# Reordering the first stretch of a two-block transformer kernel: buffers of the branch weights, norms by halves, places of copies and evacuations

## The chip, the core and the metric

One core of a Trainium2 chip. The metric is the device time of one execution of the whole program in microseconds (us); the program is launched once and computes both blocks. TensorE is called PE here, VectorE DVE, ScalarE ACT, GpSimd POOL and SyncE SP, as in the profile.

## What is computed

Input: 256 tokens of width 1024, all in f32. The reference runs two blocks one after the other.

The first block: a modulation vector is made from c; then h = x·(1+scale)+shift goes through one wide projection into q, k, v, z, xbc, dt and gate logits. The two branches, and the place where they meet:

```python
y_attn = diff_attention(q, k, v, lam, ...) @ w_attn_branch
y_ssd = mamba2_branch(z, xbc, dt_raw, ...) @ w_ssd_branch
g_attn, g_ssd = split(sigmoid(g_logits), 2)
mixed = (g_attn * y_attn + g_ssd * y_ssd) @ w_out
x = layer_norm(ALPHA * x + gate1 * mixed, ln1_g, ln1_b)
...
y_ffn = peer_ffn(h2, w_query, sub_keys, expert_u, expert_v)
```

diff_attention has 8 heads of two softmaxes each. mamba2_branch takes a causal convolution of 4 taps and a Silu of xbc, a scan with 32 heads in 4 groups (here one chunk of 256 tokens, so a matrix of decays per head from the running sum `cum` of dt·a), multiplies with silu(z), and normalises each of the 4 groups of 512 channels (a group norm with a weight). peer_ffn picks, for each token, 8 heads × 16 experts by product keys, and fetches for each the 1024 numbers of expert_u and of expert_v: a dot product with the token, gelu, a weight, and a weighted sum.

The second block has two layers: an RG-LRU mixer (projection, convolution, gates, scan) with an MLP, and a sparse latent attention (16 heads of 64; index scores from 8 heads pick 64 keys for a token; latent queries q·w_uk, logits, softmax, latent values) with an MLP, each behind an RMS norm.

## The kernel before

The program is written by hand, engine by engine: each engine has its instructions in a fixed order, and every dependence is a semaphore. Channels lie on the 128 partitions and tokens on the free axis; the 256 tokens are two halves u = 0, 1 of 128. Weights come as a stream of 1 MB tiles (128 × 8 × 256 f32). SP fetches them into a ring of 4 slots (`ring`; 7 later); some tiles have homes in other buffers. `us(u)` is the slice of a half, `made`/`taken` tell that a PSUM bank is filled or read out.

**Three stretches.** First the modulation, the input projection, the two branches, `w_out`, and the first layer norm (to about 466 us). Then 256 gathers of 1 MB each: POOL issues an indirect DMA (L1472) into one of 8 buffers UV[0] to UV[7] (0 to 3 lie in AUX, 4 to 6 in CONV, 7 in V), DVE takes the dot products (L2490), ACT the gelu, the weight and a diagonal matrix (L1703, L1710, L1718), PE the weighted sum (L1073). Between them stands work of the second block for half 0, each piece at a gather number n written into the code (`if n == 139`, ...). When the gathers are done, half 1 goes through the second block: the tail, from about 1325 us on.

**The heads of the attention.** PE runs, per head h, the projection tiles that stand beside it (L747), small matmuls, `scores(h+1)` (L818, L819) and `attend(h)` (L834, L835). At h = 4 it also makes the two chunks of `cum` (L868, L869). DVE runs per head the evacuation and statistics of the scores (L2124 and after) and, one head late, `head_var` (L2226: L2156 reads a bank, L2158 is a reciprocal, L2169 the scaling). Its copies of cum (L2242) stand behind `head_var(3)` at h = 4, and `scores(5)` waits for them, as the bank is used again.

**Gate tiles and convolution.** After the heads PE projects gate tiles 0 and 1 (L747), then waits for all 24 channels of the convolution's Silu (`conv_ready`) and transposes x (L896), and makes C·B per group (L901, L902). ACT has, in this order, `g_out(0)` (an evacuation of gate tile 0, L1542), the 24 Silu (L1605, with a load of the function's table ahead of it), `g_out(1)`, the Silu of z (L1607), a Sqrt (L1609), and the segments for the decays (L1620, L1626).

**Group norm and branch tiles.** 16 head pairs give `ys_gated`. PE sums squares per group (`gn`), runs attention-branch tiles 0 to 3 (L747, `project("attn", t)`), and then the 8 tiles of `w_ssd_branch` (L947): tile i is column tile t = i // 2 and half g = i % 2 of the 2048 rows, so tile 0 needs groups 0 and 1 of the normed values, tile 1 groups 2 and 3. Each tile is used twice: by `ssd_tile(0, i)` here, and by `ssd_tile(1, i)` later, among the first gathers. Tiles 2t and 2t+1 add into one bank of two; DVE's `ssd_taken(u, t)` (L2332, L2335) empties it, and tile 4 waits for `ssd_taken(0, 0)`. Then come the four out tiles (L969).

`group_norm(g)` on DVE is a reciprocal of a row of 256 (L2306) and four products of 256 (L2309), each of which adds one to `ys_ready`. The order on DVE is `group_norm(0)`, `group_norm(1)`, `attn_out(3)` (L2295, evacuation of the last attention tile), `group_norm(2)`, `group_norm(3)`, `ssd_taken(0, 0..3)`.

The eight tiles have these places: 0 in V (UV[7]), 1 and 2 in two free stretches of PROJ, 3 and 4 in UV[4] and UV[5], which lie in CONV and come free when the group sums are made, and 5 to 7 in ring slots. SP issues them (L688) in the order `SSD_FETCH` with waits of its own: the head pairs for the second stretch of PROJ, the group sums for the CONV buffers, and for tiles from 4 on the landing of the tile four before and the last use of the slot. Then SP goes on with the query tiles (L694, L697). The first gather into a buffer that holds a branch tile waits on POOL (L1462) until the tile's second use is done (`SSD_BUFFERS`).

**Later pieces.** `latent_queries(u)` (L1193) makes 16 products of 64 rows: four banks, each with four heads of one parity, and the heads of a parity lie in the upper or the lower 64 rows. `rms2(0, "mix0", ...)` on DVE (L2550, L2553) is the norm ahead of the recurrent projection (L1106), at n = 139. ACT's `probs_exp` (L1834) is at n = 229 and 232, DVE's `normalise` at n = 232 and 235.

## Time and profile before

| | |
|---|---|
| median of three runs | 1806.98 us |
| the runs | 1809.32, 1806.98, 1804.71 us |
| the profiled execution | 1801.48 us |
| its span | 1799.6 us |
| mean granted clock of PE | 0.936 |
| busy: PE, DVE, ACT, POOL | 87%, 50%, 31%, 19% |
| moved by DMA | 564.08 MB, mean 313 GB/s |

The span is the time from the first to the last instruction of the core in the profiled execution; all start times below are counted from its beginning. The profiled execution is 5.5 us under the median. In a timeline a line is a run of instructions of one kind, with its start, its length, the number of instructions (a matmul in f32 shows as two), and in brackets how long the engine had stood idle before it and which instruction released it. A share of busy time is a mean over three stretches with different limits, so rows are read by stretch.

### The profile page before, as it was taken

What the parts mean: (1) busy time and instruction counts of PE and PEld (TensorE: products, weight loads), DVE (VectorE), ACT (ScalarE), POOL (GpSimd) and SP (SyncE); (2) the same over time, 40 slices, a digit from 0 to 9 for tenths busy, and PEclk for the clock granted to TensorE, in tenths of its full rate; (3) what the DMA queues carried; (4) which work ended last, traced back from release to release, by engine and by line L of the source; (5) the groups of instructions that cost most, each with busy time, mean ns of one, the idle gap of its engine ahead of it and who ended that gap; (6) DMA issues with size and microseconds to landing.
All of it is one profiled execution on the core that took longest, in us unless ns stands there. A gap on an engine that the chain in (4) does not pass through costs nothing.

```text
span 1799.6 us, 28114 instructions
## 1 busy us (share of the span) xinstructions
PE 1566.7 (87%) x11196; PEld 1250.2 (69%) x11196; DVE 902.5 (50%) x2350; ACT 564.6 (31%) x1558; POOL 335.5 (19%) x319
## 2 busy tenths in 40 slices
PE   4999999999989777656786989786899999999998
PEld 4888878889965332111554877562579999989998
DVE  5653474652667666666878655667353210321200
ACT  0112225840244344434483221336424100132000
POOL 0000000000143334444333221335300000020000
PEclk9999999999999787878898999897999999999999
DMA  9873348381499999999999999999977988746884
GB/s 397 348 277 104 137 121 254 119 333 44 164 420 394 421 421 422 421 419 421 385 407 415 420 421 420 421 417 373 415 282 253 324 292 296 258 166 221 288 290 137
DMA packets 85587, 564.08 MB, mean 313 GB/s; under 512 B 8864, under 2 KB 17600, under 8 KB 18000
## 3 DMA queue, kind: packets, MB, share of 16 engines
q0 software_dynamic: 39776, 289.46, 39.3%
q1 hardware_dynamic: 38000, 248.70, 37.6%
q10 hardware_dynamic: 7680, 24.11, 4.1%
q8 instruction: 89, 1.46, 0.3%
q14 instruction: 42, 0.34, 0.1%
HBM read 558.01 MB, written 4.23 MB: 312 GB/s over the span
## 4 chain that ended last, share of the span: by engine, by line
PE 67%; DMA 16%; DVE 8%; ACT 5%; issue 2%; POOL 1%; ACTq 0%; SPq 0%; DVEq 0%
PE PS L1106 31%; PE PS L747 13%; DMA ring<-in_stream_dram 6%; PE PS L1073 6%; DMA AUX<-in_peer_uv_dram,SCR 6%; DMA CONV<-in_peer_uv_dram,SCR 4%; PE PS L1053 2%; PE PS L947 2%; PE PS L969 2%; PE PS L811 2%; PE PS L786 1%; DVE AUX L2490 1%; PE PS L1006 1%; ACT PROJ L1718 1%; PE PS L1148 1%
## 5 line engine op out<-in xcount | busy, mean ns | idle before, releaser
L1106 PEld LDWEIGHTS PS<-H,ring 128*128 128x128 f32 x2176 | 251.9, 195 | 28.9 <-issue 28.0
L1106 PE MATMUL PS<-H,ring 128*128 128x128 f32 x2176 | 258.5, 280 | 6.5 <-DMA ring<-in_stream_dram 5.4
L1073 PE MATMUL PS<-AUX,PROJ 64*64 64x512 f32 x920 | 153.8, 750 | 121.3 <-ACT PROJ L1718 121.0
L1106 PEld LDWEIGHTS PS<-PROJ,ring 128*128 128x128 f32 x1760 | 203.0, 195 | 24.7 <-issue 13.7
L1106 PE MATMUL PS<-PROJ,ring 128*128 128x128 f32 x1760 | 208.7, 279 | 7.4 <-DMA ring<-in_stream_dram 6.9
L747 PE MATMUL PS<-H,ring 128*128 128x256 f32 x896 | 197.5, 381 | 0.0
L1472 POOL DMA_INDIRECT AUX<-in_peer_uv_dram,SCR x122 | 136.9, 1122 | 296.9 <-PE PS L1073 265.2
L747 PEld LDWEIGHTS PS<-H,ring 128*128 128x128 f32 x896 | 169.7, 191 | 24.6 <-issue 2.1
L2490 DVE CUSTOM_DVE_ANT_0 AUX<-AUX,PROJ 128x1024 f32<-128x1024 f32 x122 | 147.9, 1220 | 64.7 <-DMA AUX<-in_peer_uv_dram,SCR 64.6
L1073 PEld LDWEIGHTS PS<-AUX,PROJ 64*64 64x64 f32 x920 | 29.0, 153 | 205.0 <-ACT PROJ L1718 193.0
L2490 DVE CUSTOM_DVE_ANT_0 CONV<-CONV,PROJ 128x1024 f32<-128x1024 f32 x100 | 123.0, 1236 | 59.8 <-DMA CONV<-in_peer_uv_dram,SCR 59.8
L1472 POOL DMA_INDIRECT CONV<-in_peer_uv_dram,SCR x100 | 112.7, 1127 | 190.9 <-PE PS L1073 133.8
L1703 ACT ACTIVATE small<-small 128x1 f32<-128x1 f32 x256 | 51.0, 199 | 304.0 <-DVE small L2490 299.4
L1073 PE MATMUL PS<-CONV,PROJ 64*64 64x512 f32 x712 | 108.1, 691 | 33.4 <-ACT PROJ L1718 33.1
L2615 DVE TENSOR_TENSOR X<-PS,X 128x256 f32<-128x256 f32 x32 | 13.6, 424 | 214.3 <-PE PS L1106 214.3
L1106 PE MATMUL PS<-H,AUX 128*128 128x128 f32 x832 | 94.9, 275 | 0.0
L1106 PEld LDWEIGHTS PS<-H,AUX 128*128 128x128 f32 x832 | 93.9, 192 | 0.0
L1106 PE MATMUL PS<-PROJ,AUX 128*128 128x128 f32 x800 | 92.3, 276 | 1.5 <-DVE PROJ L2610 1.5
L1106 PEld LDWEIGHTS PS<-PROJ,AUX 128*128 128x128 f32 x800 | 90.7, 192 | 2.4 <-issue 2.1
L1718 ACT ACTIVATE PROJ<-con,small 128x64 f32<-128x64 f32 x232 | 80.7, 348 | 22.1 <-ACT small L1710 1.1
L1073 PEld LDWEIGHTS PS<-CONV,PROJ 64*64 64x64 f32 x712 | 22.7, 147 | 91.3 <-ACT PROJ L1718 76.7
L1481 POOL TENSOR_TENSOR PROJ<-PROJ 128x256 f32<-128x256 f32 x12 | 8.9, 739 | 405.4 <-ACT PROJ L1751 405.3
(407 smaller groups left out, 2140.8 us busy)
## 6 DMA issues: line engine op xcount, KB each, us to landing
ring<-in_stream_dram SPq DMA_DIRECT2D x172, 1024.0 KB, 6.6
AUX<-in_stream_dram SPq DMA_DIRECT2D x52, 1024.0 KB, 4.9
AUX<-in_ada_dram POOLq DMA_DIRECT2D x16, 1024.0 KB, 9.9
PROJ<-in_ada_dram ACTq DMA_DIRECT2D x4, 1024.0 KB, 19.9
AUX<-in_ada_dram SPq DMA_DIRECT2D x4, 1024.0 KB, 20.2
AUX<-in_stream_dram ACTq DMA_DIRECT2D x4, 1024.0 KB, 13.4
PROJ<-in_stream_dram ACTq DMA_DIRECT2D x3, 1024.0 KB, 38.2
bias_skewed<-AUX ACTq DMA_DIRECT2D x1, 3072.0 KB, 37.3
```

The source lines that it names most:

```text
L747: mm = pe.matmul(acc(n, c), w[:, k, c * P:(c + 1) * P], src[:, g * DC + k, :], start=(g == 0 and k == 0 and (c == 0 or groups == 1)), stop ...
L786: mm = pe.matmul(PS[:, t, c * TOK:(c + 1) * TOK], w[:, k, c * P:(c + 1) * P], H[:, k, :], start=(k == 0 and c == 0), stop=(k == DC - 1), s ...
L811: mm = pe.matmul(acc(n, c), H[:, k, c * P:(c + 1) * P], w[:, k, :], start=(k == 0), stop=(k == DC - 1))
L947: mm = pe.matmul(o[:, c * P:(c + 1) * P], w[:, k, c * P:(c + 1) * P], YS[:, DC * g + k, us(u)], start=(g == 0 and k == 0 and c == 0), stop ...
L969: mm = pe.matmul(o[:, c * P:(c + 1) * P], w[:, k, c * P:(c + 1) * P], MIX[:, k, us(u)], start=(k == 0), stop=(k == DC - 1))
L1053: mm = pe.matmul(acc(n, c), w[:, k, c * P:(c + 1) * P], H[:, k, :], start=(k == 0), stop=(k == DC - 1))
L1073: mm = pe.matmul(y_half(t, r)[64 * c:64 * c + 64, :], DIAG[turn % ND][rows, :], UV[b][rows, D + 512 * c:D + 512 * (c + 1)], start=(k == 0) ...
L1106: mm = pe.matmul(acc2(u, n)[:, c * P:(c + 1) * P], w[:, k, c * P:(c + 1) * P], src, start=(g == 0 and k == 0 and (c == 0 or groups == 1)), ...
L1472: pool.indirect_dma_start(out=UV[b], out_offset=None, in_=io["peer_uv"], in_offset=bass.IndirectOffsetOnAxis(ap=EIDX[:, n // SPT, n % SPT: ...
L1703: act.activation(GEL[:, n % 16:n % 16 + 1], DOT[:, n % 16:n % 16 + 1], ACT.Gelu).then_inc(S("gelu_ready"), 1)
L1718: act.activation(DIAG[turn % ND], IDENT64, ACT.Copy, scale=W16[:, col:col + 1]).then_inc(S("diag_ready"), 1)
L2490: dve.tensor_tensor_reduce(UV[b][:, 0:D], UV[b][:, 0:D], H2T[n // SPT], 1.0, 0.0, ALU.mult, ALU.add, DOT[:, n % 16:n % 16 + 1]).then_inc(S ...
```

## The change

- **Places of the branch tiles.** Tiles 1 and 2 go to UV[4] and UV[5], tiles 3 and 4 to the two stretches of PROJ. SP's order becomes 0, 3, 4, 1, 2, 5, 6, 7; its wait for the head pairs stands at tile 4, the one for the group sums at tile 1. The first gathers into UV[4] and UV[5] wait for the second use of tiles 1 and 2.
- **Group norm by halves.** `group_norm(g, u)` works on 128 columns: the four groups of half 0, then `attn_out(3)`, then the four groups of half 1. `ys_ready` counts to 32, and PE waits for it at each half's first use. SP's wait ahead of the query tile in UV[3] goes with it.
- **ACT's order.** The 24 Silu come first, then `g_out(0)`, the Silu of z, the Sqrt, `g_out(1)`.
- **DVE's order.** At h = 4 the copies of cum stand ahead of `head_var(3)`.
- **Latent queries.** Two banks are opened at a time, and heads of the one and of the other alternate.
- **Due times.** `probs_exp` at n = 228, not 229; `rms2(0, "mix0")` at n = 140, not 139; `normalise` at n = 231, not 232.

```diff
--- before.py
+++ after.py
@@ -242,8 +242,8 @@
 QUERY_AT = {16: 3, 30: 4, 44: 5, 60: 6, 76: 7}
 SSD_TILES = 8
 SSD_RING = 5
-SSD_FETCH = (0, 1, 2, 5, 6, 3, 4, 7)
-SSD_BUFFERS = {7: 0, 4: 3, 5: 4}
+SSD_FETCH = (0, 3, 4, 1, 2, 5, 6, 7)
+SSD_BUFFERS = {7: 0, 4: 1, 5: 2}
 OUT_TILES = 4
 OUT_HOMES = (0, 1, 2, 6)
 
@@ -466,7 +466,7 @@
         def ssd_weights(i):
 
             if i < SSD_RING:
-                return (UV[7], flat(PROJ[:, 48:56, :]), flat(PROJ[:, 24:32, :]), UV[4], UV[5])[i]
+                return (UV[7], UV[4], UV[5], flat(PROJ[:, 48:56, :]), flat(PROJ[:, 24:32, :]))[i]
             return ring[:, (TILE0["ssd"] + i) % SLOTS, :]
 
         def out_weights(t):
@@ -680,9 +680,9 @@
                     sp.wait_ge(S(f"tile_used{s}"), t // SLOTS - 1)
                 if i == 0:
                     sp.wait_ge(S("seg_ready"), 16)
-                if i == 2:
+                if i == 4:
                     sp.wait_ge(S("ys_gated"), SSD_HEADS // 2)
-                if i == 3:
+                if i == 1:
                     for g in range(GROUPS):
                         wait_made(sp, ("gn", g))
                 sp.dma_start(ssd_weights(i), io["stream"][t]).then_inc(S(f"tile_landed{s}"), 16)
@@ -693,7 +693,7 @@
                     sp.wait_ge(S(f"tile_used{s}"), t // SLOTS - 2)
                     sp.dma_start(ring[:, s, :], io["stream"][t + OUT_TILES]).then_inc(S(f"tile_landed{s}"), 16)
                     sp.wait_ge(S("homes_landed"), 128)
-                    sp.wait_ge(S("ys_ready"), 4 * GROUPS)
+                    sp.wait_ge(S("ys_ready"), 8 * GROUPS)
                     sp.dma_start(UV[3], io["stream"][t + OUT_TILES + 1]).then_inc(S("homes_landed"), 16)
                     continue
                 else:
@@ -942,8 +942,8 @@
                 o, w = ssd_bank(t), ssd_weights(i).rearrange("p (k n) -> p k n", k=DC)
                 for c in range(2):
                     for k in range(DC):
-                        if u == 0 and t == 0 and c == 0:
-                            pe.wait_ge(S("ys_ready"), DC * g + k + 1)
+                        if t == 0 and c == 0:
+                            pe.wait_ge(S("ys_ready"), 4 * GROUPS * u + DC * g + k + 1)
                         mm = pe.matmul(o[:, c * P:(c + 1) * P], w[:, k, c * P:(c + 1) * P], YS[:, DC * g + k, us(u)],
                                        start=(g == 0 and k == 0 and c == 0), stop=(g == 1 and k == DC - 1), skip_group_check=True)
                 if u:
@@ -1186,13 +1186,16 @@
                 pe.wait_ge(S("ukuv_landed"), 16)
                 wait_col_taken(pe, u, "att_in", 5)
                 wait_col_taken(pe, u, "att_in", 6)
-                for q in range(4):
-                    o = open_bank(pe, ("ql", u, q))
-                    for e, h in enumerate(query_heads(q)):
-                        a, b = 64 * (h % 2), 64 * (h % 2) + 64
-                        mm = pe.matmul(o[:, e * P:(e + 1) * P], UK[a:b, h // 2, :], QT2[u][a:b, h // 2, :],
-                                       start=True, stop=True)
-                    made(mm, ("ql", u, q))
+                for q in (0, 2):
+                    banks = [open_bank(pe, ("ql", u, q + r)) for r in range(2)]
+                    for e in range(4):
+                        for r in range(2):
+                            h = query_heads(q + r)[e]
+                            a, b = 64 * (h % 2), 64 * (h % 2) + 64
+                            mm = pe.matmul(banks[r][:, e * P:(e + 1) * P], UK[a:b, h // 2, :], QT2[u][a:b, h // 2, :],
+                                           start=True, stop=True)
+                            if e == 3:
+                                made(mm, ("ql", u, q + r))
 
             def logits(u, b):
                 m, w = HEADS_IN[u], KEYS_OF[u]
@@ -1598,15 +1601,14 @@
                     act.wait_ge(S("ada_tiles"), 24 * DC)
                     act.dma_start(SELH, io["selh"]).then_inc(S("bias_consts_landed"), 16)
                     act.dma_start(RELB, io["relb"]).then_inc(S("bias_consts_landed"), 16)
-            g_out(0)
-
             for c in range(24):
                 act.wait_ge(S("conv_sum"), c + 1)
                 act.activation(CONV[:, c, :], CONV[:, c, :], ACT.Silu).then_inc(S("conv_ready"), 1)
-            g_out(1)
+            g_out(0)
             act.activation(Z[:, :, :], Z[:, :, :], ACT.Silu).then_inc(S("z_ready"), 1)
             act.wait_ge(S("da_var"), HEADS)
             act.activation(MIX[:, :, :], MIX[:, :, :], ACT.Sqrt).then_inc(S("da_rstd"), 1)
+            g_out(1)
 
             def segment(h):
 
@@ -1936,7 +1938,7 @@
                     relu_dots(0)
                 if n == 220:
                     latent_queries_out(0)
-                if n in (229, 232):
+                if n in (228, 232):
                     probs_exp(0, 2 * (n == 232))
                     probs_exp(0, 2 * (n == 232) + 1)
                 if n in (234, 238):
@@ -2223,6 +2225,11 @@
                     did(dve.tensor_scalar(X_SHIFT, b, ALPHA, None, ALU.mult))
                     settle()
                     did(dve.tensor_tensor(H_SHIFT, H_SHIFT, mod[:, 24:32], ALU.add))
+                if h == 4:
+                    for t in range(TT):
+                        wait_made(dve, f"cum{t}")
+                        taken(dve.tensor_copy(cum[:, t, :], bank(f"cum{t}")[:, 0:32]), f"cum{t}")
+                        wait_taken(dve, f"cum{t}")
                 if h:
                     head_var(h - 1)
                 if h == 3:
@@ -2236,11 +2243,6 @@
 
                     dve.scalar_tensor_tensor(dtA[:, :, :], dt_[:, :, :], -1.0, over(arow[:, 0, :], TT), ALU.mult, ALU.mult)\
                         .then_inc(S("dta_ready"), 1)
-                if h == 4:
-                    for t in range(TT):
-                        wait_made(dve, f"cum{t}")
-                        taken(dve.tensor_copy(cum[:, t, :], bank(f"cum{t}")[:, 0:32]), f"cum{t}")
-                        wait_taken(dve, f"cum{t}")
 
 
             head_var(HEADS - 1)
@@ -2301,13 +2303,13 @@
                 settle()
                 dve.tensor_tensor(a[:, 0, :], a[:, 0, :], a[:, 1, :], ALU.add).then_inc(S("squares_added"), 1)
 
-            def group_norm(g):
+            def group_norm(g, u):
                 wait_taken(dve, ("gn", g))
-                did(dve.reciprocal(AUX[:, 28 + g, :], AUX[:, 28 + g, :]))
+                did(dve.reciprocal(AUX[:, 28 + g, us(u)], AUX[:, 28 + g, us(u)]))
                 settle()
                 for k in range(4 * g, 4 * g + 4):
-                    dve.scalar_tensor_tensor(YS[:, k, :], YS[:, k, :], pc("ssd_norm_w", k), AUX[:, 28 + g, :], ALU.mult, ALU.mult)\
-                        .then_inc(S("ys_ready"), 1)
+                    dve.scalar_tensor_tensor(YS[:, k, us(u)], YS[:, k, us(u)], pc("ssd_norm_w", k), AUX[:, 28 + g, us(u)],
+                                             ALU.mult, ALU.mult).then_inc(S("ys_ready"), 1)
 
             did(dve.tensor_tensor(IDENT64, ident[:, 0:64], ident[:, 64:P], ALU.add))
             dve.wait_ge(S("g_ready"), 2)
@@ -2318,12 +2320,12 @@
             add_squares(2)
             add_squares(3)
             attn_out(2)
-            group_norm(0)
-            group_norm(1)
+            for g in range(GROUPS):
+                group_norm(g, 0)
             attn_out(3)
-            group_norm(2)
-            group_norm(3)
-            dve.wait_ge(S("ys_ready"), 4 * GROUPS)
+            for g in range(GROUPS):
+                group_norm(g, 1)
+            dve.wait_ge(S("ys_ready"), 8 * GROUPS)
 
             def ssd_taken(u, t):
                 ssd_made(dve, u, t)
@@ -2762,7 +2764,7 @@
                 if n == 136:
                     norm2(0)
                     gain2(0)
-                if n == 139:
+                if n == 140:
                     rms2(0, "mix0", "mix_g", 0)
                 if 144 <= n < 148:
                     rec_conv(0, 2 * (n - 144), 2)
@@ -2798,7 +2800,7 @@
                     keep_top(0, range(2 * (n - 220), 2 * (n - 220) + 2))
                 if 226 <= n < 230:
                     shift_logits(0, n - 226)
-                if n in (232, 235):
+                if n in (231, 235):
                     normalise(0, 2 * (n == 235))
                     normalise(0, 2 * (n == 235) + 1)
                 if 245 <= n < 249:
```

## Rows read from the trace of the kernel before

**Rows 1.** Page, part 2: 40 slices of 45 us, PE busy and GB/s.

```profile
PE   4999999999989777656786989786899999999998
...
GB/s 397 348 277 104 137 121 254 119 333 44 164 420 394 421 421 422 421 419 421 385 407 415 420 421 420 421 417 373 415 282 253 324 292 296 258 166 221 288 290 137
```

**Rows 2.** Windows: busy time of PE, PEld, DVE, ACT, POOL, then PEclk, DMA share, GB/s.

```profile
412.00:466.00 54.00, 52.04 (x445) 51.41 (x444) 11.65 (x38) 6.66 (x16) 0.00 (x0) 0.97 0.00 1
```

**Rows 3.** Timeline of POOL, 466 to 479 us: start, duration, instruction, idle time before it.

```profile
467.00 1.03 POOL L1472 DMA_INDIRECT V<-in_peer_uv_dram,SCR  x1 [151.19 <-DVE SCR L2430]
...
478.07 0.94 POOL L1472 DMA_INDIRECT CONV<-in_peer_uv_dram,SCR  x1 [8.77 <-PE PS L947]
```

**Rows 4.** Timeline of PE around heads 5 and 6.

```profile
235.47 0.27 PE L828 MATMUL PS<-con,SCR 128*128 128x128 f32 x1
237.77 0.60 PE L818 MATMUL PS<-PROJ 64*128 64x128 f32 x3 [2.02 <-DVE dts L2242]
...
240.65 1.82 PE L747 MATMUL PS<-H,ring 128*128 128x256 f32 x5
...
257.41 0.27 PE L828 MATMUL PS<-con,SCR 128*128 128x128 f32 x1
...
259.25 1.03 PE L747 MATMUL PS<-H,ring 128*128 128x256 f32 x4
```

**Rows 5.** Timeline of DVE, 235 to 238 us.

```profile
235.46 0.42 DVE L2156 TENSOR_SCALAR PROJ<-PS 128x256 f32<-128x256 f32 x1 [2.78 <-PE PS L840]
235.91 1.75 DVE L2158 RECIPROCAL PROJ<-PROJ 128x256 f32<-128x256 f32 x1
```

**Rows 6.** Timeline of ACT, 298 to 309 us.

```profile
298.78 0.66 ACT L1542 ACTIVATE PROJ<-PS 128x256 f32<-128x256 f32 x2 [6.08 <-PE PS L747]
...
300.75 7.45 ACT L1605 ACTIVATE CONV<-CONV 128x256 f32<-128x256 f32 x24
```

**Rows 7.** Timeline of PE, 308 us.

```profile
308.26 3.89 PE L896 MATMUL PS<-con,CONV 128*128 128x128 f32 x32 [2.17 <-ACT CONV L1605]
```

**Rows 8.** Timeline of PE, the branch tiles, 398 to 432 us.

```profile
398.91 3.73 PE L947 MATMUL PS<-PROJ,V 128*128 128x128 f32 x32
...
405.86 8.04 PE L947 MATMUL PS<-PROJ 128*128 128x128 f32 x56 [1.70 <-DVE PROJ L2309]
413.74 7.31 PE L947 MATMUL PS<-PROJ,CONV 128*128 128x128 f32 x64
...
431.60 3.62 PE L969 MATMUL PS<-PROJ,AUX 128*128 128x128 f32 x31
```

**Rows 9.** Timeline of DVE, 392 to 397 us.

```profile
392.75 1.75 DVE L2306 RECIPROCAL AUX<-AUX 128x256 f32<-128x256 f32 x1 [1.52 <-ACT AUX L1656]
394.54 1.67 DVE L2309 SCALAR_TENSOR_TENSOR PROJ<-PROJ,par,AUX 128x256 f32<-128x256 f32 x4
```

**Rows 10.** Timeline of DVE, 873 to 877 us.

```profile
873.72 0.95 DVE L2550 RECIPROCAL SCR<-SCR 128x128 f32<-128x128 f32 x1 [4.96 <-ACT SCR L1756]
874.71 2.19 DVE L2553 SCALAR_TENSOR_TENSOR H<-X,par,SCR 128x128 f32<-128x128 f32 x8
```

**Rows 11.** Timeline of SP's queue, 392 us.

```profile
392.27 0.86 SPq L688 DMA_DIRECT2D CONV<-in_stream_dram  x2
```

**Rows 12.** DMA issues, 360 to 500 us: count, KB, median us to landing.

```profile
CONV<-in_stream_dram SPq DMA_DIRECT2D x2, 1024.0 KB, 8.3
```

**Rows 13.** Timeline of PE: scores of head 6, index dots, latent queries.

```profile
257.94 0.63 PE L819 MATMUL PS<-PROJ 64*128 64x256 f32 x4
...
1560.02 2.96 PE L1182 MATMUL PS<-V 64*128 64x256 f32 x16
...
1574.58 2.79 PE L1193 MATMUL PS<-PROJ,AUX 64*128 64x128 f32 x32 [0.68 <-ACT PROJ L1760]
```

**Rows 14.** Timeline of PE, 1241 us.

```profile
1240.99 1.99 PE L1073 MATMUL PS<-AUX,PROJ 64*64 64x512 f32 x8 [4.86 <-ACT PROJ L1718]
```

**Rows 15.** Part 6 of the page: DMA issues, KB each, median us to landing.

```profile
AUX<-in_ada_dram SPq DMA_DIRECT2D x4, 1024.0 KB, 20.2
```

## The prediction, made before the changed kernel had run

> **What bounds the kernel now.** I read the busy strip first [rows 1]: TensorE (PE) is at 90% or more in nearly every slice from 45 to 585 us and again from 1305 us on, while between them it falls as low as 50% and the GB/s line stands near 421. So three stretches follow one another: a first one bound by PE, the gather loop bound by DMA, a tail bound by PE. The second thing to see is how a gain in the first stretch can reach the end. From 412 to 466 us the DMA moves 1 GB/s [rows 2], and POOL's first gather leaves only when DVE has made the indices, after a wait of 151 us [rows 3]. Nothing is queued ahead of the gathers there, so whatever the first stretch saves moves the whole loop and the tail with it. Within that stretch I looked for the places where PE stands still, and for what released it: the three longest between 200 and 450 us are touched by the change. I count the sum against the profiled execution (1801.48 us, span 1799.6), which is 5.5 us below the median of the three runs (1806.98), and subtract it from both.
>
> **The cum copies ahead of the head's variance.** PE issues its last small matmul at 235.47 and cannot begin the scores of head 5 before 237.77; 2.02 us of that is idle, released by DVE's copy of cum [rows 4]. DVE idled 2.78 us before 235.46 and then ran head 3's scaling and a reciprocal of 1.75 us ahead of that copy [rows 5]. Copied first, cum lands in that idle time, and the two displaced instructions are wanted by nobody on PE's path. From the last small matmul to the next projection it takes 240.65 − 235.47 = 5.18 us, against 259.25 − 257.41 = 1.84 us at the next head [rows 4]; the excess of 3.3 is the 2.0 idle and 1.3 of slower work. I take **−3.3**; at least −2.0 (the idle alone), at most −3.9 (the next projection still starts slow).
>
> **The two gate evacuations behind the convolution's Silu.** ACT waits 6.08 us for g tile 0's matmuls, evacuates it, loads a table and only then runs 24 Silu in 7.45 us [rows 6]; PE has its gate tiles done and idles 2.17 us until the last of these [rows 7]. Without g_out(0) in front the table load and the Silu run in the 6 us of waiting and end at 292.7 + 1.3 + 7.45 = 301.5, while PE is ready for them at 306.1: a margin of 4.6. g_out(0) follows at 301.5, g_out(1) comes after the Sqrt; their banks are next written by gate tile 2 and later ones, which come behind the transposes. What ACT has left (Z's Silu, the Sqrt, the segments) moves ahead by more than PE does. I take **−2.2**; between 0 (if a bank is wanted sooner than I see) and −2.2.
>
> **The group norm by halves.** The eight branch tiles begin at 398.91 and the out tiles at 431.60: 32.7 us. From 413.74 on five of them take 17.86, or 3.57 each, so eight at that pace take 28.6; PE idled 1.70 us before 405.86 for DVE's fourth group, and the tiles around this pause ran slowly [rows 8]. Before, DVE spends 3.38 us on a group of 256 columns (392.75 to 394.54 for the reciprocal, 1.59 more for four products) [rows 9]. On 128 columns the same pair of operations takes 0.99 from start to start and 2.10 for eight [rows 10], so a half group costs 0.99 + 1.05 = 2.04, and eight of them 16.3 instead of 13.5. DVE's total grows by 2.8, but the order changes: the first halves are ready at 392.75 + 4 × 2.04 = 400.9, and PE wants the third and fourth group from 402.5. The attention evacuation then ends at 401.7, before its bank is wanted at 406; the second halves end at 409.8, and the first evacuation behind them (two operations of 0.42) at 410.7, wanted by tile 4 at 413.2. I take **−4.1**; between −1.7 (the idle alone) and −4.1. DVE's rows bear out in small what the Trainium skill (VectorE: DVE Perf Modes, Rules for kernel authors and the section on the fixed extra latency) holds against this part: count instructions, since each pays a fixed cost; what it would do at full weight is a rival below.
>
> **Branch tiles in other buffers.** On SP's queue tiles 3 and 4 now go ahead of tiles 1 and 2. Tile 3 keeps an early slot; tile 4 waits for the head pairs, for tile 0 to land and for the first attention tile to be used, all of it before the branch tiles begin, and is wanted at 413.2. Tiles 1 and 2 go out at 392.3 behind the wait for the group sums, and queued behind them are tiles 5, 6 and 7, of which 5 also waits until 1 has landed. The two tiles that left then in the kernel before landed 8.3 us after issue in the median [rows 11, 12], so tile 1 is there at 400.6 and PE wants it at 402.5; tile 5, issued about 400.6, lands near 409 and is wanted at 416.8. The query tile waits for 32 instead of 16 products, near 410, long before it is used. **0** here; the other end is the slower rival. On POOL the third and fourth gather waited 8.77 us and more for the second uses of tiles 3 and 4 [rows 3]; now they wait for tiles 1 and 2, two tiles or 7 us sooner. PE and not the DMA paces the loop until 590 us, with GB/s at 164 and 394 in slices 11 and 13 against 420 [rows 1], so I take **0**, down to −5 if the 2 MB moved ahead (at 421 GB/s) were all to be saved.
>
> **Latent queries.** The sixteen products of the second half take 2.79 us on PE's path in the tail, those of the first half lie inside the DMA-bound loop (0). Of matmuls with 64 rows, the four entries of the scores, which alternate upper and lower rows, took 0.63 (0.158 each), the sixteen of the same shape that don't 2.96 (0.185 each) [rows 13]: 15% less, so 2.79 × 0.15 = **−0.4**, between 0 and −1.4 (half the time). By the Trainium skill (TensorEngine Tiling (Array Packing), Key Properties) the two row tiles run independently and in parallel; the sum would then hold −1.4 here, which the entries of the scores do not bear out.
>
> **Three due times.** Moving rms2 from 139 to 140, behind the next dot, lets that dot fill DVE's 4.96 us of idling before 873.72 instead of standing behind 0.99 + 2.10 us of norm [rows 10]. PE then reaches the recurrent projection earlier; GB/s dips to 385 in that slice (855 to 900) [rows 1], so DMA had slack that an earlier release of buffers gives back. **−1.5**, between +1.2 (one dot now ahead of the norm) and −2.0. The exponentials and their normalisation a step earlier (228, 231): PE idles 4.86 us before 1240.99 behind ACT [rows 14], and GB/s dips to 373 in that slice; ACT's wait of about a microsecond for the next dot can be covered. **−0.7**, between +1.0 and −1.3.
>
> **Sum.** −3.3 − 2.2 − 4.1 + 0 − 0.4 − 1.5 − 0.7 = −12.2: 1789.3 on the profiled execution, **1794.8** on the median.
>
> **Rivals.**
> 1. The pauses go only in part: what counts is idle alone (2.0 + 1.7), the gate part half (1.1), and the due times trade a dot for a norm (0): about −5 to −6, 1801.5. For it: each pause ends a few tenths before the next thing is due. Against: margins of 2 to 4.6 us.
> 2. More: the gathers moved ahead count in part, −3 besides, 1792. For it: once the loop is bound by DMA, bytes moved early are bytes saved. Against: the loop is paced by PE for 100 us after them.
> 3. The first stretch's gain is hidden, as the loop ends by its DMA anyway: about 1806 to 1807. Against: 1 GB/s ahead of the first gather [rows 2].
> 4. The halves cost as much as wholes, 3.38 each. Then the first are ready at 406.3, so nothing is won, and tile 4 waits for 420.6 + 0.85 where it began near 417.3 before: +4.1 and −12.2 + 4.1 = −4.0 in all, 1803. Against: the 128-column rows [rows 10]. It is what the skill's rule would do at full weight.
> 5. **Slower:** tile 1 lands late behind its new wait. Place: PE at tile 1, then again at tile 5, which is issued only when 1 has landed. It begins to cost beyond 402.5 − 392.3 = 10.2 us of landing. With a landing of 20.2 us, the slowest of SP's rows [rows 15], tile 1 is there at 412.5, tile 5 at 432.7, and the last tile ends at 443.4, 11.8 later than before; with −8.1 from the rest that is +3.7, 1810.7. The total turns positive at about 18 us. For it: the wait for the group sums now stands before a tile needed second. Against: 8.3 in that place, and two tiles fewer in the DMA just before 392.
>
> **Chances.** A measurement here can tell 0.3%, 5.4 us, from no change. Forecast 0.66; rival 1 0.16, of which two thirds are beyond 5.4 us; rival 2 0.09; rival 3 0.05; rival 4 0.01; rival 5 0.03. Faster 0.66 + 0.11 + 0.09 = 0.86, same 0.05 + 0.05 + 0.01 = 0.11, slower 0.03. The least gains of the parts sum to −3.7 + 2.2 = −1.5, but not all of them come together; the greatest to −15 and −20 with the gathers. The range takes rivals 1 and 2 and the better half of the bounds, 1789 to 1802.5.
>
> **What would show it.** Right: PE's scores of head 5 begin without a wait on cum; the transposes follow gate tile 1 at once; eight branch tiles take under 29.5 us; first gather about 9 us earlier, gathers 3 and 4 about 7 more; the loop ends 10 to 12 us earlier and the tail keeps its length. Wrong: a wait on the branch tiles' DMA near 402 or 417, a wait of PE on DVE at tile 4, or a gather loop that ends where it did.

## The result and the profile after

The changed kernel takes 1787.53 us (median of four runs, 1783.9 to 1790.95) where the kernel before took 1808.06 in the same session: ratio 0.9889, 95% interval 0.9864 to 0.9914, so about 20 us less (16 to 25). Measured again later it was 1784.53 against 1802.29, ratio 0.9895 (0.9871 to 0.9920). The forecast of 12.2 us had the sign, but not the size, and 1787.53 lies 1.5 us under the range.

The profiled execution of the changed kernel took 1786.57 us, span 1784.8. Its busy strip and GB/s line, 40 slices of 44.6 us:

```profile
PE   4999999999989777655886988787889999999998
...
GB/s 397 347 268 118 122 139 260 121 302 76 218 405 368 420 420 421 421 420 420 398 414 415 420 421 420 420 419 402 421 291 247 328 291 298 257 177 226 286 291 134
```

The picture is the old one, shorter: PE at 90% and more from the second slice to the eleventh, then the loop at 420 GB/s, then the tail. What to see is slice 11, 218 GB/s where 164 stood in [rows 1]: the gathers start earlier. I now go through the places of the forecast. Timeline of PE around head 5 (start, duration, instruction, count, in brackets idle time before it):

```profile
238.53 0.27 PE L828 MATMUL PS<-con,SCR 128*128 128x128 f32 x1
238.74 0.50 PE L818 MATMUL PS<-PROJ 64*128 64x128 f32 x4
...
240.36 4.91 PE L747 MATMUL PS<-H,ring 128*128 128x256 f32 x22
...
256.53 0.27 PE L828 MATMUL PS<-con,SCR 128*128 128x128 f32 x1
```

The scores follow the last small matmul at once; 1.83 us later the projection runs, where it took 5.18 in [rows 4]. Up to the same small matmul of the next head it takes 256.53 − 238.53 = 18.00 us against 257.41 − 235.47 = 21.94, 3.9 us less. The transposes follow gate tile 1 without a pause, where [rows 7] showed 2.17 us:

```profile
298.14 7.07 PE L747 MATMUL PS<-H,ring 128*128 128x256 f32 x32
305.05 3.83 PE L896 MATMUL PS<-con,CONV 128*128 128x128 f32 x32
```

On DVE a half group takes 391.52 − 389.48 = 2.04 us, as reckoned, and the second halves are done at 406.5:

```profile
389.48 0.95 DVE L2308 RECIPROCAL AUX<-AUX 128x128 f32<-128x128 f32 x1 [1.52 <-ACT AUX L1658]
...
391.52 0.95 DVE L2308 RECIPROCAL AUX<-AUX 128x128 f32<-128x128 f32 x1
...
405.39 1.14 DVE L2311 SCALAR_TENSOR_TENSOR PROJ<-PROJ,par,AUX 128x128 f32<-128x128 f32 x4
406.57 0.42 DVE L2334 TENSOR_TENSOR PROJ<-PS,PROJ 128x256 f32<-128x256 f32 x1
```

and on PE the eight branch tiles run from 395.64 to 424.22, 28.6 us instead of 32.7 in [rows 8], without a wait on DVE or on the DMA:

```profile
395.64 3.73 PE L947 MATMUL PS<-PROJ,V 128*128 128x128 f32 x32
399.21 7.31 PE L947 MATMUL PS<-PROJ,CONV 128*128 128x128 f32 x64
406.35 7.31 PE L947 MATMUL PS<-PROJ 128*128 128x128 f32 x64
413.50 10.88 PE L947 MATMUL PS<-PROJ,ring 128*128 128x128 f32 x96
424.22 5.97 PE L969 MATMUL PS<-PROJ,AUX 128*128 128x128 f32 x52
```

The first gather is issued at 458.00 instead of 467.00, the third and fourth 7 us more ahead (timeline of POOL; the fifth waits for the same weighted sum as before, now 7.70 us, and leaves 16.13 us after the first as before, so up to there nothing is won by them):

```profile
458.00 1.03 POOL L1475 DMA_INDIRECT V<-in_peer_uv_dram,SCR  x1 [145.47 <-DVE SCR L2432]
...
461.93 0.94 POOL L1475 DMA_INDIRECT CONV<-in_peer_uv_dram,SCR  x1 [1.62 <-PE PS L947]
465.50 0.94 POOL L1475 DMA_INDIRECT CONV<-in_peer_uv_dram,SCR  x1 [2.63 <-PE PS L947]
474.13 0.94 POOL L1475 DMA_INDIRECT V<-in_peer_uv_dram,SCR  x1 [7.70 <-PE PS L1073]
```

At gather 140 the dot now runs in the idle time ahead of the norm (DVE, the changed kernel):

```profile
866.17 1.22 DVE L2492 CUSTOM_DVE_ANT_0 AUX<-AUX,PROJ 128x1024 f32<-128x1024 f32 x1
...
870.12 0.95 DVE L2552 RECIPROCAL SCR<-SCR 128x128 f32<-128x128 f32 x1 [2.73 <-ACT SCR L1758]
```

Here are PE's weighted sums of gathers 139 and 140 and the first tile of the recurrent projection, first of the kernel before, then of the changed one where the two sums are one line of 16:

```profile
876.08 1.09 PE L1073 MATMUL PS<-AUX,PROJ 64*64 64x512 f32 x8 [1.77 <-ACT PROJ L1718]
879.16 1.09 PE L1073 MATMUL PS<-AUX,PROJ 64*64 64x512 f32 x8 [1.99 <-ACT PROJ L1718]
880.18 5.42 PE L1106 MATMUL PS<-H,ring 128*128 128x128 f32 x32
```

```profile
872.49 2.01 PE L1073 MATMUL PS<-AUX,PROJ 64*64 64x512 f32 x16 [1.78 <-ACT PROJ L1720]
874.43 3.84 PE L1106 MATMUL PS<-H,ring 128*128 128x128 f32 x32
```

and the granted clock of the five microseconds from the projection's start on (windows; the number before the DMA share is PEclk, the mean over the window of a clock that stands at full, 1.00, or at half), before and after:

```profile
880.00:885.00 5.00, 5.00 (x33) 4.82 (x30) 4.83 (x18) 1.09 (x4) 0.94 (x1) 0.66 0.95 344
```

```profile
874.00:879.00 5.00, 5.00 (x48) 3.86 (x40) 4.83 (x22) 1.05 (x4) 2.19 (x2) 1.00 0.98 382
```

From sum 139 to the projection it takes 874.43 − 872.49 = 1.94 us instead of 880.18 − 876.08 = 4.10, as the pause of 1.99 us is gone: 2.2 us. Then the first tile takes 3.84 us instead of 5.42, at a clock of 1.00 instead of 0.66: 1.6 us more. This is the term that was mis-sized most. The latent queries of half 1 take 2.06 us instead of 2.79 [rows 13]:

```profile
1562.15 2.06 PE L1195 MATMUL PS<-PROJ,AUX 64*128 64x128 f32 x32 [0.63 <-issue]
```

Shifts against the kernel before, each the difference of two starts in the rows here and in the groups above:

| place | before | after | shift |
|---|---|---|---|
| last small matmul before head 5's scores | 235.47 | 238.53 | +3.06 |
| next projection | 240.65 | 240.36 | −0.29 |
| transposes | 308.26 | 305.05 | −3.21 |
| first branch tile | 398.91 | 395.64 | −3.27 |
| out tiles | 431.60 | 424.22 | −7.38 |
| first gather | 467.00 | 458.00 | −9.00 |
| recurrent projection | 880.18 | 874.43 | −5.75 |
| latent queries, half 1 | 1574.58 | 1562.15 | −12.43 |
| end of the span | 1799.6 | 1784.8 | −14.8 |

The steps of −3.35, −2.92 and −4.11 are the forecast's three parts (the second holds some tenths of the first, as the projection before began slowly). But +3.06 stands in front of the first edit, and between the first gather and gather 140 the table loses several microseconds. Of the 3.06, 1.39 is there when the projection begins (62.39 against 61.00 us), as PE's first weights landed later (24.05 against 23.16) and its first tile ran slower; the other 1.67, and by the windows the larger part of the loss in the loop, come from the granted clock, which fell at other places in this execution (from 144 to 148 us the profile of before has 1.00). Windows of the changed kernel, and then the later two in its second profile:

```profile
144.00:148.00 4.00, 4.00 (x18) 3.46 (x18) 2.21 (x10) 0.62 (x4) 0.00 (x0) 0.59 0.02 4
527.00:534.00 7.00, 5.84 (x22) 2.62 (x23) 6.69 (x24) 3.35 (x13) 2.69 (x3) 0.51 1.01 421
561.00:565.00 4.00, 3.66 (x18) 2.05 (x19) 3.29 (x8) 1.30 (x5) 1.30 (x1) 0.57 1.01 428
```

```profile
527.00:534.00 7.00, 4.76 (x29) 2.93 (x30) 6.69 (x27) 4.42 (x16) 3.44 (x4) 1.00 1.01 421
561.00:565.00 4.00, 4.00 (x36) 3.61 (x39) 2.69 (x6) 0.37 (x2) 1.20 (x1) 1.00 1.01 424
```

In the later two windows it is the same program and the same work, with PEclk 0.51 and 0.57 once and 1.00 the next time. So one pair of profiles carries some 3 to 5 us of chance each way, and an edit is better read from its own place than from the end.

### The profile page after: what moved, and what is told of

Read it like the earlier page. It is cut to its first block, busy times and chain, and to the rows that moved or that the text cites. A ratio compares the mean times of both kernels' runs of the same rounds, so it can differ in the third digit from the quotient of the medians.

```text
span 1784.8 us, 28136 instructions
## 1 busy us (share of the span) xinstructions
PE 1558.9 (87%) x11196; PEld 1244.2 (70%) x11196; DVE 905.0 (51%) x2370; ACT 564.0 (32%) x1558; POOL 333.4 (19%) x319
## 4 chain that ended last, share of the span: by engine, by line
PE 68%; DMA 16%; DVE 8%; ACT 5%; issue 2%; POOL 1%; ACTq 0%; SPq 0%; DVEq 0%
PE PS L1106 30%; PE PS L747 14%; DMA AUX<-in_peer_uv_dram,SCR 6%; DMA ring<-in_stream_dram 6%; PE PS L1073 6%; DMA CONV<-in_peer_uv_dram,SCR 3%; PE PS L947 2%; PE PS L1053 2%; PE PS L969 2%; PE PS L811 2%; PE PS L786 1%; DVE AUX L2492 1%; PE PS L1006 1%; ACT PROJ L1720 1%; PE PS L1148 1%
## 5 line engine op out<-in xcount | busy, mean ns | idle before, releaser
L1106 PE MATMUL PS<-H,ring 128*128 128x128 f32 x2176 | 254.6, 277 | 6.5 <-DMA ring<-in_stream_dram 5.5
```

What stands on the lines that cost most here:

```text
L1106: mm = pe.matmul(acc2(u, n)[:, c * P:(c + 1) * P], w[:, k, c * P:(c + 1) * P], src, start=(g == 0 and k == 0 and (c == 0 or groups == 1)), ...
```

## The experiments

**Both kernels again, unchanged.** No edit.

> The kernel before, unchanged, to see how much of the -20.5 us between the medians is in one execution of either kernel. Theory A (the profiled execution of before was a lucky one): its profile was 1801.48 us against a median of 1808.06, so a second profile is longer, 1805 to 1810, and the extra time lies in places that the change does not touch, where the granted clock fell in one execution and not in the other (one such fall of 3.4 us cost 1.7 us at 1594 us in the first profile). Rival (profiles are shorter than timed executions by a fixed amount): the second profile is near 1801 again. Timed ratio 1.000, within 0.25%.

> The changed kernel, unchanged, as a second profile of it and a second measurement. Theory A: ratio 0.989 again (0.987 to 0.991), first gather at 457 to 459 us or 3 us sooner if the projection's fall of the clock at 145 us (3 us) is missing this time; the loss of 4.2 us against before at gathers 18 to 36 (two falls of the clock, at 527 and 561 us) is chance and may be gone. Rival (that loss is the change's own, as the first gathers run ahead of their weights): falls of the clock at the same two places and the same 4.2 us.

before_again: 1802.24 against 1802.29, ratio 0.9989 (0.9974 to 1.0005); its profile took 1801.67 us. So theory A fell: the second profile is as long as the first. The rival of a fixed distance falls with it, since the timed median came down to the profile; the kernel before ran at 1808 in the first session and at 1802 here, and only ratios are compared from here on. after_again: ratio 0.9895, profile 1783.96 us, span 1782.1; the two falls of the clock at gathers 18 to 36 were gone, as the two windows above show, so they were chance.

**First stretch alone, due times alone.** Kernel before with the edits of the first four parts, and with these three lines only:

```diff
-                if n in (229, 232):
+                if n in (228, 232):
...
-                if n == 139:
+                if n == 140:
...
-                if n in (232, 235):
+                if n in (231, 235):
```

> Kernel before with the first stretch's four parts alone (cum copies, gate evacuations, norms by halves, branch tiles), without the latent queries and the three due times. By the landmarks in the two profiles the parts gave 3.9 + 2.3 + 4.2 = 10.4 us: theory, 10.4 us less than before, ratio 0.9943. Rival 1 (the stretch carries the whole effect and the due times nothing): ratio 0.989. Rival 2 (the loop ends by its DMA and hides it): ratio 0.998 or more.

> Kernel before with the three due times alone (rms2 at 140, probs_exp at 228, normalise at 231). By the landmarks the shift grew by 2.2 us at gather 140 and by 4.3 us between gathers 228 and 240, part of that from falls of the clock. Theory: 3.3 to 6.5 us less than before, ratio 0.9964 to 0.9982. Rival (they matter only in this pair of profiles): ratio 0.999 to 1.000. As I had forecast: 2.2 us, 0.9988.

first_only: 0.9931 (0.9905 to 0.9957), 12.4 us at 1802; no rival fits. due_only: 0.9972 (0.9955 to 0.9989), 5.0 us (2.0 to 8.1), in the middle of the theory and over twice the 2.2 of the forecast, which the interval just holds. Rival 3 of the forecast, that the loop hides what the first stretch wins, is out.

**The due times apart, the latent queries, and all but the exponentials.** rms_only has the middle line of the diff above, exps_only the other two; latent_only has the alternating heads; all_but_exps is the changed kernel with 229 and 232 put back.

> Kernel before with rms2 at 140 alone. In the three profiles that have this edit PE reaches the recurrent projection about 2.2 us earlier against its surroundings, and then gains another 1.3 us, since the granted clock does not fall at the projection's start (in the two profiles of before it fell there, near 880 us, for 3.4 us). Theory: the step is worth 3.5 us (2.2 of order, 1.3 of clock), the shift against before grows by 3 to 4 us at the projection's first matmuls and stays so to the end of the loop; ratio 0.998. Rival: only the forecast 1.5, and what more there is comes from the exponentials.

> Kernel before with probs_exp at 228 and normalise at 231 alone. Theory: the order saves 1.3 us (2.2 us at the first table load, which starts right behind gelu 228 instead of 229, less 0.9 for the one gelu chain more that stands between the two groups of exponentials), and whatever else the profiles show between gathers 222 and 250 (4.3 us in all) is where clock falls and POOL's own tensor_tensor happened to lie; ratio 0.9993. Rival: the step itself is worth 4 us, ratio 0.998.

> Kernel before with the alternating latent queries alone. The sixteen products of half 1 took 2.79 us and in the changed kernel's profile 0.6 us less. Theory: 0.6 us, not to be told from none in the timed rounds, ratio 0.9996; the products take 2.1 to 2.3 us in the profile. Rival by the rule of two row tiles at once: 1.4 us, ratio 0.9992, the products take 1.4 us.

> The changed kernel with probs_exp and normalise put back to 229 and 232. Theory (order worth 1.3 us): ratio 0.9900 to 0.9905 where the changed kernel has 0.9890 to 0.9895. Rival (worth 4 us): ratio 0.9915 or more. If the first stretch is worth 10.4 to 12.4, rms2 3.5 and the latent queries 0.6, the sum is 14.5 to 16.5, ratio 0.992 to 0.991.

rms_only: 0.9979 (0.9963 to 0.9995), 3.8 us, as the theory had it. The interval, 0.9 to 6.7 us, does not exclude the forecast's 1.5, but the traces do. From sum 139 to the projection's second tile PE took 10.29 to 10.84 us in all ten profiles with the norm at 139 (886.55 − 876.08 = 10.47 in the first), and 6.73 in five of the six with it at 140, rms_only among them: 3.7 us. In the sixth, all_but_exps, the clock fell there all the same, and it took 8.30. At gather 200 the dot still comes 2.8 us sooner after that of gather 130 (mean of the six against the ten), so most of it is kept.

exps_only: 0.9997 (0.9981 to 1.0012), no difference that can be told; with all_but_exps at 0.9905 (0.9882 to 0.9927) against 0.9889 and 0.9895 of the whole, the rival of 4 us finds no support: the interval of exps_only ends at 3.4 us, though that of all_but_exps does not exclude it. In the changed kernel PE's pause at the first exponentials is no shorter, 5.24 us against 4.86 [rows 14], and a second one stands ten microseconds on, as before (4.05 us against 3.74); the pauses were moved, not removed:

```profile
1229.76 3.69 PE L1073 MATMUL PS<-AUX,PROJ 64*64 64x512 f32 x16 [5.24 <-ACT PROJ L1720]
...
1239.36 1.09 PE L1073 MATMUL PS<-CONV,PROJ 64*64 64x512 f32 x8 [4.05 <-ACT PROJ L1720]
```

latent_only: 0.9993 (0.9977 to 1.0008), not to be told from none; in its profile the products took 2.06 us, the theory's end and not the 1.4 of the rival.

**The four parts of the first stretch, one at a time.** Each is the kernel before with its hunks of the diff alone: copies_only, gates_only, halves_only (with its counts of `ys_ready`), tiles_only (places, `SSD_FETCH`, `SSD_BUFFERS` and SP's two waits).

> Kernel before with the cum copies ahead of head_var(3) alone. Theory: 3.9 us less from head 5 on (2.0 of idle, 1.9 of slower scores and projection, as the granted clock does not fall there any more), and nothing given back later, since the DMA moves 1 GB/s before the first gather: first gather at 463 us, ratio 0.9978. As I had forecast: 3.3 us, 0.9982. Rival (idle only): 2.0 us, 0.9989.

> Kernel before with ACT's new order alone. Theory: PE's transposes follow gate tile 1 without a wait, 2.3 to 2.7 us less, ratio 0.9986. Rival (the gate evacuations, now late, hold a bank): a wait of PE at gate tile 2 and less than 1 us saved.

> Kernel before with the group norm by halves alone, the branch tiles in their old buffers (the tiles from 3 on then come from the CONV buffers as before). Theory: the eight branch tiles take 28.6 us instead of 32.7, 4.1 less, ratio 0.9977, with no wait of PE on DVE at tile 4. Rival (the branch tiles' new places are needed for it): tile 1 still waits, 2 us or less saved.

> Kernel before with the branch tiles' buffers, fetch order and gather waits alone. Theory: gathers 3 and 4 are issued 7 us sooner, but no dot of the first twelve comes sooner, since PE paces the loop there: 0, ratio 1.000. Rival 1 (bytes moved ahead count once the DMA bounds the loop): up to 5 us, ratio 0.997. Rival 2 (tile 1 lands late behind the group sums): slower, a wait of PE on the DMA near 402 us.

copies_only: 0.9981 (0.9962 to 1.0000), 3.4 us. Its first gather came at 467.01 and not at 463, since in that execution the clock fell early in the projection and once more at the transposes; from the place itself it gave what was expected. gates_only: 0.9981 (0.9962 to 1.0001), 3.4 us; from head 5's projection to the transposes it took 64.86 us against 67.61, 2.8 less. With the cum copies in both it is 64.69 in the changed kernel against 67.03 in copies_only, 2.3 less. halves_only: 0.9975 (0.9956 to 0.9995), 4.5 us; the tiles keep their old buffers and run without a wait, 398.77 to 427.35, so the new places are not needed for it:

```profile
398.77 3.73 PE L947 MATMUL PS<-PROJ,V 128*128 128x128 f32 x32
402.34 7.31 PE L947 MATMUL PS<-PROJ 128*128 128x128 f32 x64
...
427.35 2.84 PE L969 MATMUL PS<-PROJ,AUX 128*128 128x128 f32 x24
```

tiles_only: 1.0002 (0.9983 to 1.0022). The third gather follows the second by 2.6 us instead of 9.7, and the fifth again waits 7.70 us for the weighted sum:

```profile
471.55 1.03 POOL L1472 DMA_INDIRECT V<-in_peer_uv_dram,SCR  x1 [151.47 <-DVE SCR L2430]
...
475.48 0.94 POOL L1472 DMA_INDIRECT CONV<-in_peer_uv_dram,SCR  x1 [1.62 <-PE PS L947]
...
487.69 0.94 POOL L1472 DMA_INDIRECT V<-in_peer_uv_dram,SCR  x1 [7.70 <-PE PS L1073]
```

On PE the wait that stands there is still DVE's, 1.70 us, and none on the DMA, so the slower rival of the forecast, tile 1 landing late behind its new wait, did not come about either:

```profile
410.13 8.56 PE L947 MATMUL PS<-PROJ,CONV 128*128 128x128 f32 x56 [1.70 <-DVE PROJ L2309]
```

Nor do the two transfers moved ahead count later: from the first gather to the dot of gather 100 it takes 299.2 us in the mean of the five profiles with the new places, and 298.6 in the eleven with the old ones.

**Is it the idle time or the clock? And do the tiles count in company?** filled_pause is the kernel before with a pause that PE works through; all_but_tiles is the changed kernel with the tiles' old places.

```diff
-                pe.transpose(o[:, 0:P], a[:, 0:P], ident)
-                pe.transpose(o[:, P:2 * P], a[:, P:2 * P], ident)
-                made(pe.transpose(o[:, 2 * P:3 * P], a[:, 2 * P:3 * P], ident), ("t", h))
+                for r in range(7 if h == 4 else 1):
+                    pe.transpose(o[:, 0:P], a[:, 0:P], ident)
+                    pe.transpose(o[:, P:2 * P], a[:, P:2 * P], ident)
+                    mm = pe.transpose(o[:, 2 * P:3 * P], a[:, 2 * P:3 * P], ident)
+                made(mm, ("t", h))
```

> Kernel before, with the three transposes of head 4 written seven times instead of once (same inputs, same bank, the last one counts): PE works through the pause of 2.0 us at 235.7 us, and the scores of head 5 still wait for cum as before. Theory (of the 3.9 us that the cum copies give, 1.9 is the granted clock, which falls because of the pause): the clock does not fall after it, the way from the last small matmul's time to the next projection shortens from 5.2 to 3.9 us and the projection's first matmuls run at full pace: 1.5 to 1.9 us less than before up to the next head, ratio 0.9990. Rival (the scores and the projection run slowly there for another reason, whatever PE did before): the same slow stretch, no gain, or a loss of some tenths.

> The changed kernel with the branch tiles in their old buffers, old fetch order and old gather waits. Theory (the tiles' places are worth nothing, in company as alone): ratio 0.989 to 0.990, as the changed kernel, gathers 3 and 4 issued 7 us later and the dots from 3 on at the same distance from the first gather. Rival (together with the other parts the earlier gathers count, which is why the parts alone sum to 16.5 and the whole gives 19 to 20): ratio 0.991 or more.

In filled_pause PE repeats its transposes from 237.46 to 239.65, waits no more than some tenths, and goes on:

```profile
237.46 0.27 PE L827 MATMUL PS<-con,SCR 128*128 128x128 f32 x1
...
239.65 0.27 PE L829 MATMUL PS<-con,SCR 128*128 128x128 f32 x1
...
241.81 3.40 PE L747 MATMUL PS<-H,ring 128*128 128x256 f32 x15
...
257.99 0.27 PE L829 MATMUL PS<-con,SCR 128*128 128x128 f32 x1
```

```profile
238.00:240.00 2.00, 1.94 (x19) 1.71 (x17) 1.93 (x4) 0.04 (x1) 0.00 (x0) 1.00 0.86 311
240.00:242.00 2.00, 2.00 (x13) 1.62 (x14) 1.01 (x8) 0.45 (x1) 0.00 (x0) 1.00 0.40 168
```

The clock stays at 1.00, where the kernel before has 0.60 and 0.54 behind its pause:

```profile
238.00:240.00 2.00, 2.00 (x10) 1.26 (x10) 0.92 (x7) 0.00 (x0) 0.00 (x0) 0.60 0.24 98
240.00:242.00 2.00, 2.00 (x8) 1.69 (x7) 1.89 (x7) 1.07 (x4) 0.51 (x1) 0.54 0.00 0
```

From the first transpose to the projection it takes 241.81 − 237.46 = 4.35 us; before, from 235.25, where that transpose began, to 240.65, 5.40. The next matmuls of the projection run at full pace too, 15 in 3.40 us (0.23 each), where [rows 4] has 5 in 1.82 (0.36 each). Up to the last transpose of the next head it takes 257.99 − 237.46 = 20.53 us against 257.41 − 235.25 = 22.16. So with the same wait for cum but no pause, 1.6 us of the 3.9 come back: the theory holds in the profile. The timed ratio, 0.9994 (0.9978 to 1.0010), is as expected but too wide to bear it alone. The Trainium skill (TensorE: Matmul & The Clock Gate, Why this matters for your kernels) warns of idle gaps of PE between bursts, after which its clock goes back to the low level. The gaps it warns of are longer than this one; here 2.0 us were enough, and the measurement decides.

The other traces bear this out, and limit it. In all nine profiles in which this pause stands the clock fell behind it, and in none of the seven without it (filled_pause is one) did it fall there. Behind the 1.70 us at the branch tiles it fell in nine profiles of ten, but behind the 2.17 us at the transposes only in two of ten, so that a pause of that length does not always have this price. What sets them apart was not tried.

all_but_tiles: 0.9895 (0.9873 to 0.9918), the ratio of the whole. Gathers 3 and 4 go out at 467.26 and later again, the fifth as far behind the first (16.1 us) as in the changed kernel:

```profile
456.19 1.03 POOL L1475 DMA_INDIRECT V<-in_peer_uv_dram,SCR  x1 [147.10 <-DVE SCR L2432]
...
467.26 0.94 POOL L1475 DMA_INDIRECT CONV<-in_peer_uv_dram,SCR  x1 [8.77 <-PE PS L947]
...
472.32 0.94 POOL L1475 DMA_INDIRECT V<-in_peer_uv_dram,SCR  x1 [0.55 <-PE PS L1073]
```

So no gain from the tiles' places can be told, alone or in company; each of the two intervals is some 4 us wide to either side, and the start times show none.

## Why the forecast was wrong

| part | forecast | alone, timed | in the profiles, at its place |
|---|---|---|---|
| cum copies | 3.3 | 3.4 | 3.4 to 3.9 |
| gate evacuations | 2.2 | 3.4 | 2.3 to 2.8 |
| norm by halves | 4.1 | 4.5 | 4.1 |
| branch tiles | 0 | −0.4 | 0 |
| latent queries | 0.4 | 1.3 | 0.7 |
| rms2 behind dot 140 | 1.5 | 3.8 | 2.2 + 1.6 |
| exponentials | 0.7 | 0.5 | not read apart |
| sum | 12.2 | 16.5 | |

The timed column is one minus the ratio, times 1802 us; each entry carries an interval of some 3 us to either side.

- **The mechanisms of the first stretch stood.** The three pauses in the first stretch went, nothing took their place, and the stretch's gain reached the end; the halves cost 2.04 us each against 1.69 for half of a whole [rows 9], DVE's total growing as the Trainium skill's rule on instruction counts would have it (VectorE: DVE Perf Modes, Rules for kernel authors) and PE not touched by it.
- **The step that failed is the term for rms2**, "−1.5, between +1.2 and −2.0". It named the dot's place in DVE's order, PE's earlier arrival and slack of the DMA, but gave no working for the 1.5 and left the clock out. By the rows, PE came to the projection 2.2 us sooner, and with the pause ahead of it the low clock of its first tile vanished: 1.6 us more. The 3.8 of the rows and the 3.7 over the other traces lie outside the bounds that I gave, and the timed 3.8 agrees with them. I had seen in the first part that the work after a pause runs slowly, and priced it there; I did not look for the same behind the other pause. That the clock fell because of this pause is shown by all ten profiles with the old order against one of six with the new; the pause was not filled by itself.
- **That term is not the whole miss.** With 3.8 in its place the sum is 14.5 and the time 1792.5, still inside the range. The first stretch, 9.6 in the forecast, gave 12.4 timed (7.7 to 17.1); in the traces the first gather comes at 457.3 us in the mean of the five profiles that have the copies, the gates and the halves, and at 467.8 in the seven that have none of them, 10.5 later. Which term holds the rest is not known.
- **The bounds were too narrow elsewhere too.** The cum copies were taken at 3.3 with 3.9 as the end; the gates' place gave 2.3 to 2.8 against an end of 2.2. For the latent queries the row of the scores gave 15%, by a length of four entries against one of sixteen, in which the last matmul's run-out weighs differently; the products took 26% less (2.06 of 2.79). Tiles that work independently and in parallel, as the Trainium skill has them (TensorEngine Tiling (Array Packing), Key Properties), would have come to half; the trace is between the two.
- **The term for the exponentials is not borne out.** It rested on a shorter pause, and the pause is as long as before; the timed 0.5 cannot be told from none.
- **Rival 2 came nearer to the time (1792) with the wrong mechanism**: it asked for more by way of the earlier gathers, and those show no gain. Rivals 1, 3, 4 and 5 are refuted by first_only and the places in the profiles.
- **What stays open**: the parts one at a time sum to 16.5 us, and first_only, due_only and latent_only to 12.4 + 5.0 + 1.3 = 18.7; the whole gives 19 to 20. The difference is inside what the intervals allow (the whole's reaches down to 14.4), so a further gain in company is not shown. Over the 105 timed executions of the kernel before in the later sessions, 1794 to 1810 us, a longer time goes with a lower mean granted clock (correlation −0.76); that the falls which come and go make up much of the spread is likely by this, but where they lay is not known.

## What to carry to other kernels

Price a pause of TensorE as its idle time plus the slow stretch behind it: look at the granted clock in the row after each pause, in more than one execution, and look behind every pause that a change removes, not only the first. Here one pause was followed by a fall each time and another in two profiles of ten. Issue order is cheap to change, so go by the waits in the trace, and ask for each what could run in that idle time; but the transfers moved ahead here won nothing that could be told, as PE's work paced the loop behind them. Read an edit at its own place in the trace, as ends of two executions differ by several microseconds for reasons the edit has no part in.

## What the runs showed of the hardware that was not expected

Falls of the granted clock to about half come at changing places in the same program. At 527 to 534 us the changed kernel had 0.51 in one profile and 1.00 in the other. A small operation of DVE takes longer while POOL runs an elementwise one: in the kernel before, the same tensor_scalar on 128 × 4 numbers took 1.26 us and 0.17 us,

```profile
1228.45 1.26 DVE L2695 TENSOR_SCALAR small<-small 128x4 f32<-128x4 f32 x1
...
1231.73 0.17 DVE L2695 TENSOR_SCALAR small<-small 128x4 f32<-128x4 f32 x1
```

and during the long one POOL ran a tensor_tensor of 1.27 us that begins and ends with it:

```profile
1228.41 1.27 POOL L1447 TENSOR_TENSOR PROJ<-PROJ,SCR 128x512 f32<-128x512 f32 x1
```

In the sixteen traces this operation took 0.17 us in all 135 cases in which POOL ran no elementwise operation at the time, and 0.27 to 1.30 us in the 57 in which it did. That the one holds the other is read from the coincidence in time, and was not tried by itself.
